# A decoder block on eight cores: fixed PSUM banks for the retention's small products

**Profiler page.** How to read it: one execution, slowest core, us unless ns; L and a number is a source line. 1 busy time by engine, 2 the same in 40 slices (tenths; PEclk the granted TensorE clock), 3 DMA queues, 4 the chain that set the end, 5 groups by cost and what they waited for, 6 DMA issues and landing times.

```text
span 1980.7 us, 29298 instructions; the slowest of 8 cores (1976.8 to 1980.7 us)
## 1 busy us (share of the span) xinstructions
PE 1901.6 (96%) x9760; PEld 908.6 (46%) x9760; DVE 966.2 (49%) x1908; ACT 716.9 (36%) x1277; POOL 539.3 (27%) x613
## 2 busy tenths in 40 slices
PE   2999899999999999999999999999999998999998
PEld 1444444444445444444444544444444454444443
DVE  2457653343635756234464675523465466543225
ACT  1455514123345543312244652422224466141112
POOL 0135432112023732311103453122101444421220
PEclk9999999999999999999999999999999999999999
DMA  9445455355646236445383334643456242453432
GB/s 196 91 74 80 93 136 99 53 109 94 137 77 108 53 96 148 76 86 121 59 183 64 75 65 122 134 85 70 104 107 146 44 86 57 117 106 64 86 64 85
DMA packets 41583, 190.64 MB, mean 96 GB/s; under 512 B 12000, under 2 KB 12256, under 8 KB 25056
## 3 DMA queue, kind: packets, MB, share of 16 engines
q0 software_dynamic: 18576, 134.36, 39.3%
q1 hardware_dynamic: 22864, 54.43, 8.1%
HBM read 306.34 MB, written 16.78 MB: 163 GB/s over the span
## 4 chain that ended last, share of the span: by engine, by line
PE 87%; DVE 6%; issue 2%; DMA 2%; ACT 1%; DVEq 0%; SPq 0%; ACTq 0%
PE ps L348 83%; DMA gx<-x 2%; PE ps L354 2%; DVE stat L749 1%; DVE stat L761 1%; DVE stat L759 1%; DVE stat L760 1%; PE ps L423 1%; ACT ps L578 1%; PE ps L410 1%; PE ps L411 1%; DVE St L786 0%; DVE stat L756 0%; DVE stat L757 0%; PE ps L398 0%
## 5 line engine op out<-in xcount | busy, mean ns | idle before, releaser
L348 PE MATMUL ps<-ring,hT 128*128 128x512 bf16 x2048 | 461.0, 382 | 0.0
L348 PE MATMUL ps<-ring,mem 128*128 128x512 bf16 x2048 | 447.4, 379 | 0.0
L348 PE MATMUL ps<-sgh,ring 128*128 128x512 bf16 x2048 | 445.3, 379 | 0.0
L716 DVE TENSOR_TENSOR gx<-ps,gx 128x512 f32<-128x512 f32 x320 | 220.2, 690 | 219.4 <-PE ps L348 219.2
L652 ACT ACTIVATE scr<-ps 128x512 f32<-128x512 f32 x256 | 152.8, 597 | 461.5 <-PE ps L348 461.5
L348 PEld LDWEIGHTS ps<-sgh,ring 128*128 128x128 bf16 x2048 | 199.8, 98 | 238.1
L348 PE MATMUL ps<-hT,ring 128*128 128x512 bf16 x1280 | 308.4, 385 | 0.0
L348 PEld LDWEIGHTS ps<-ring,mem 128*128 128x128 bf16 x2048 | 199.5, 98 | 236.7
L348 PEld LDWEIGHTS ps<-ring,hT 128*128 128x128 bf16 x2048 | 198.4, 98 | 225.3 <-issue 4.4
L923 POOL DMA_DIRECT2D ring<-wall x128 | 71.1, 556 | 824.7 <-PE ps L348 788.3
L852 DVE TENSOR_TENSOR mem<-scr 128x512 bf16<-128x512 f32 x128 | 88.6, 692 | 350.5 <-ACT scr L652 350.5
(11 more groups left out here) (82 smaller groups left out, 1626.4 us busy)
## 6 DMA issues: line engine op xcount, KB each, us to landing
ring<-wall POOLq DMA_DIRECT2D x128, 1024.0 KB, 10.3
gx<-x SPq DMA_DIRECT2D x40, 512.0 KB, 7.3
out<-gx SPq DMA_DIRECT2D x32, 512.0 KB, 3.2
vzx<-x SPq DMA_DIRECT2D x24, 512.0 KB, 5.2
rows<-rows SPq DMA_DIRECT2D x3, 512.0 KB, 8.8
cst<-cosT SPq DMA_DIRECT2D x4, 256.0 KB, 5.1
cst<-sinT SPq DMA_DIRECT2D x4, 256.0 KB, 7.3
cbs<-cb SPq DMA_DIRECT2D x1, 288.0 KB, 4.1
```

Source lines behind the costliest of these rows:

```text
L348: ins = pe.matmul(out, lhsT=lhsT, rhs=rhs, start=i == 0, stop=i == len(pairs) - 1)
L716: dve.tensor_tensor(out=x_, in0=bank(*name)[:], in1=x_, op=ALU.add).then_inc(free(*name)[0], 1)
```

**Starting point.**

| what | value |
|---|---|
| time, median of 3 runs | 1982.99 us (1981.07 to 1983.38) |
| time of the profiled execution | 1982.36 us |
| its span on the slowest core | 1980.7 us (cores: 1976.8 to 1980.7) |
| mean granted TensorE clock of the cores | 0.994 to 0.997 |
| busy: TensorE, VectorE, ScalarE, GpSimd | 96%, 49%, 36%, 27% |
| chain that ended last, by engine | PE 87%, DVE 6%, issue 2%, DMA 2%, ACT 1% |
| one large product (8 matmuls) in the timeline, as a rule | 1.89 us from its first start to its last end |

**Task.**

```python
h = rmsnorm(x);  z = h @ w_in           # q | k | v | gate | pool channels | two branch gates
# retention: 4 heads, q and k 128 wide, v 256 wide, chunks of 128 tokens
scores = einsum(q, k) * inner_decay;  inner = einsum(scores, v)
state  = state * chunk_decay + einsum(k, zeta, v)          # from chunk to chunk
cross  = einsum(q, xi, previous state)
ret_n  = per-head normalization of (inner + cross)         # mean and variance over 256
y_ret  = (silu(g) * ret_n * gn_gain) @ w_ret_up
y_pool = multiscale_pool(pu) @ w_pool_up                   # windows 2, 4, 8, 16
x = x + (sigmoid(g_A) * y_ret + sigmoid(g_B) * y_pool) @ w_o
x = x + relu(rmsnorm(x) @ w_up)**2 @ w_down
out = rmsnorm(x)
```

**Patch.** In `psum_groups`, which gives every PSUM use its bank and its running number there, the retention's steps no longer take banks 4 and 5 by turns. `kv0` always has bank 4 and `kv1` bank 5; `sc` has bank 4, `dk` and `gt` have bank 5. `dq`, `n1` and `n2` alternate as before. The order of the instructions on every engine is the same; the semaphores and counts for which they wait follow from the table.

```diff
@@ def psum_groups(): def step(s, kind, i):
             names.append((("o", s, i, 0), 6))
             names.append((("o", s, i, 1), 7))
         elif kind in ("kv0", "kv1"):
-            little("kv", s, i, int(kind[2]))
+            names.append((("kv", s, i, int(kind[2])), 4 + int(kind[2])))
         else:
-            little(kind, s, i)
+            names.append(((kind, s, i), 4 if kind == "sc" else 5))
```

**After the run.** Faster: a run takes 1.2% less time than it did.

| | before | after |
|---|---|---|
| time, median | 1982.99 us | 1959.42 us |
| ratio, with its 95% interval | 1 | 0.9878 (0.9862 to 0.9894) |
| profiled execution: time, span | 1982.36, 1980.7 us | 1958.6 (fastest run), 1956.9 us |
| mean granted TensorE clock of the cores | 0.994 to 0.997 | 0.996 to 0.999 |
| chain that ended last: PE, DVE | 87%, 6% | 94%, 1% |

The kernel is 1.2% faster, by 23.6 us. All times, and all spans of single cores, are of executions in which the clock of the die was not lowered throughout; the first try of experiment 1 and the kernel of experiment 2 have a single such time each, and so no interval, and from the trace of experiment 2 only cores and stretches ahead of such a fall are read. The changed file has one line more above the functions, so L423 of before is L424 here, and so on for all lines.

What follows compares the result with a forecast made beforehand. The prediction took TensorE, busy for 96% of the span, to bound the kernel. Its terms, 1.5 + 1.2 + 1.0 = 3.7 us a stage, 15 us in four, gave 1968 us, range 1957 to 1977.

Steps and rivals of the forecast that it cites:

- who waits for whom: At the state products, `kv1` waits for VectorE to empty the bank of `kv0`: 20.9 us in 16 waits, which go.
- the next `o` needs the mask: After the scores' masking, `o` can start at about 188.07 in place of 188.58: 0.5 us won of 1.58.
- the three earlier rounds of a stage: Rounds of a stage ahead of the last wait: 0.5 us expected in each of three, 1.5 a stage.
- the last round with a wait: Last round, wait of 2.1 us: about 1.2 us won, and up to 1.36 us back from the product behind it.
- the limit on the waiting: Last round: by the same reckoning from the mask, about 1.2 us of the 2.1 us wait is won.
- The term for the clock: Product behind the last wait, 3.25 us instead of 1.89 by a clock dip: up to 1.36 us back, 1.0 counted.
- the way to no gain: At `o`, TensorE meets VectorE's chain with its whole wait, more 1.4 us clock dips: about 1984 us; chance of same 0.10.

Runs made afterwards that it cites:

- experiment 1: Changed kernel with `kv1` alone put back in the bank of `kv0`, run twice: first try one time, 1983.61 us; then 1984.01 us, ratio 0.9995 to before.
- experiment 2: Changed kernel with `kv1` in the bank of `kv0` for chunk 6 alone, so only the last wait of a stage returns: one time, 1968.05 us.

**Why the prediction was right in direction and 8.6 us too high.**

The measured time is 1959.42 us after 1982.99 before. The prediction said 1968 (1957 to 1977), so it had the direction and the range, and was short of the gain: 15 us forecast, 23.6 measured.

**The main cause.** In each round `kv0` updates the state of heads 0 and 1, and one round later, two small products on, `kv1` updates that of heads 2 and 3. Before, `kv1` took the PSUM bank that `kv0` had filled, and VectorE empties `kv0` only after its chain of statistics; TensorE stood idle for that 20.9 us in 16 waits. The change gives `kv1` the bank of `dk` (k turned and scaled), emptied in good time by ScalarE, and all 16 waits are gone. With `kv1` alone put back beside `kv0`, and all else changed, the kernel took 1984.01 us (0.9995 of before): this one sharing is the whole difference. With the banks of before and three small operations fewer in VectorE's chain the waits went as well, at 1951.47 us: the chain is what made them.

**Right: who waits for whom.** The prediction read from the order of the steps that `kv1` waits for `kv0`, and that the scores (`sc`), which now share the bank of `kv0`, come late enough. In the trace no wait of `sc` for VectorE's addition is listed.

**Wrong: "the next `o` needs the mask".** This was the step that failed. The prediction held that the chunk's output (`o`) waits for the mask that VectorE makes of the scores in the same round, and so that only 0.5 us of a wait of 1.58 could be won, 1.5 us in the three earlier rounds of a stage. But the step issued next to `sc(i)` is `o(i-1)`, and it reads the mask of `sc(i-1)`, made a round earlier. In the changed kernel `o` starts at 186.76 us while the mask of its round starts at 186.81. What it needs of its own round, by the program, is the gating, which empties the banks of the `o` before; the first of its two operations, 1.29 us together from 185.60, was done in time. With the earlier waits put back and the last of each stage left away the kernel took 1973.71 us: the earlier waits are worth 14.3 us, 3.6 a stage, where 1.5 was forecast, and that is nearly the whole miss of 8.6 us. With `o` made to wait for the mask of its own round the kernel took 1964.29 us: the supposed dependence would have cost 4.9 us, a little over half of the miss. The rest is size: the forecast took the loss of one round to recur in three rounds of each stage, and with the dependence written in there were 9 such waits in the kernel.

**Right in size, in part by luck: the last round with a wait.** It was put at 1.2 us of waiting and 1.0 for the clock, 2.2 a stage. Measured, by the kernel with the early waits alone against the one before: 9.9 us, 2.5 a stage (1.5 to 3.3 by the interval). But the limit on the waiting was reckoned from the same mask, and that was not what kept the rest. Of the wait of 2.10 us, 1.1 comes back in a new place: TensorE, now earlier, fills its four banks for large products while ScalarE waits for the same chain of statistics before it can empty one. The term for the clock was right in its mechanism: the slow product behind the wait, 3.2 to 3.6 us on the slowest core at a granted clock of 0.53, takes 1.89 us at 1.00, 1.3 to 1.7 us less where 1.0 was taken.

**The account.** From the wait for the copy of the state in stage 2 to the same wait in stage 3 it is 481.05 us before (1190.73 to 1671.78) and 475.03 after (1175.21 to 1650.24) on core 5, 6.0 less for a stage and 24.1 for four; 23.6 were measured. Taken from the rows of this stretch: four waits of 1.40, 0.22, 1.30 and 2.10 us gone, 5.0; the slow product, 3.17 us and now 1.89, 1.3; the new wait -1.1. That makes 5.2. Of the rest, 0.8, two small products right behind the slow one account for 0.4: before, they are slow too (0.63 and 0.62 us long; 0.39 and 0.38 in stage 0 of this core, where no product was slow), and the next large product starts 0.85 us after the first of them and not 0.44. What remains fits what a wait costs beyond its idle time: in a stream matmuls of 512 columns start every 0.22 us though each is shown 0.38 long, so that each wait also lays about 0.16 us bare, and there are three waits fewer. These 0.5 us are an estimate from the rows, not isolated by a run.

**Half right: the way to no gain.** The prediction named one: TensorE runs into the same chain of VectorE at `o`, with its whole wait. It does run into the chain, but at the bank of a gate's large product, which ScalarE must empty first, and with 1.1 us of 5.0 a stage.

The Trainium skill, page "Perfetto Trace Analysis", section "Matmuls", advises that independent groups of matmuls rotate through different PSUM banks, so that emptying one overlaps the next group. The traces agree only with an addition: the kernel before did rotate over two banks and lost 20.9 us, because the rotation set a product behind the one that is emptied latest.

That this chain is long has a second part. Its operations on 128x4 numbers take 0.16 us by themselves and up to 1.05 us while GpSimd works on its pooling. Two of the same line, in one round of the changed kernel, the first with a subtraction of GpSimd (L901) beside it:

```profile
167.88 1.28 POOL L901 TENSOR_TENSOR pbf<-ptmp,uh 128x512 bf16<-128x512 f32 x1
168.13 1.05 DVE L762 SCALAR_TENSOR_TENSOR stat<-stat 128x4 f32<-128x4 f32 x1
...
169.81 0.16 DVE L762 SCALAR_TENSOR_TENSOR stat<-stat 128x4 f32<-128x4 f32 x1
```

The long one ends at 169.18 us, GpSimd's operation at 169.16. The Trainium skill, page "SBUF — State Buffer", section "Who interferes with whom", states that a VectorE instruction with two SBUF inputs contends with a GpSimd instruction that reads SBUF, and calls the hold on the port pair they share an exclusive lock. The ends in the trace agree with it, but an operation with one input (L757, 0.84 us from 165.72, GpSimd's L896 ending at 166.53) was held as well, of which that sentence says nothing; no run here took GpSimd's work away.

**What to carry to other kernels.**

For each small product that shares a bank, write down which product had the bank before it and when that one is emptied in its engine's program order; put it behind the one that is emptied earliest, not simply in turn, and not by engine. Before a chain is named as the next limit, read the indices of what is waited for: in a pipelined loop the neighbour in the list may consume the result of the round before, as `o` did here. And a wait that goes lets the engine run ahead until it meets the same late producer elsewhere, so look at what else hangs on it; here shortening the chain by three small operations, banks untouched, was worth more (32 us) than moving the bank (23.6 us), at the price of less exact statistics.

**What the runs showed of the hardware.**

Where TensorE had been idle for 2.10 us ahead of `kv1`, the next large product ran at a mean granted clock of 0.53, in 3.2 to 3.6 us and not 1.89, in all four stages of the slowest core before; behind waits of 0.2 to 1.6 us in this part of the kernel products kept 1.89 us. One such wait in a stage is enough: with the last wait alone put back (2.17 us, the other three away) that product took 3.38 us at 0.55 in a stage where the clock had been 1.00, and the mean granted clock of the cores was 0.994, as before, and not 0.997. But the length of the wait does not decide it alone. Over all 8 cores before, the product behind the wait of 2.1 us was slow in 23 of 32 cases and took 1.89 us in the other 9, as on core 5 in stage 0, behind 2.11 us; what made the difference stays open. The metric follows the slowest core, and the two slowest before, 4 and 7, had the slow product in all four stages. So 1.3 to 1.7 us of the 6 us that a stage gained are clock and not waiting, and a list of waits doesn't show them.
